# A hybrid decoder step: eight groups of page numbers loaded earlier, and a new order of work from the sixth projection item on

**Profile.** How to read it: one execution, slowest core, us unless ns; L and a number is a source line. 1 busy time by engine, 2 the same in 40 slices (tenths; PEclk the granted TensorE clock), 3 DMA queues, 4 the chain that set the end, 5 groups by cost and what they waited for, 6 DMA issues and landing times.

```text
span 552.4 us, 9724 instructions
## 1 busy us (share of the span) xinstructions
PE 501.7 (91%) x3667; PEld 416.6 (75%) x3667; DVE 330.2 (60%) x511; ACT 171.6 (31%) x252; POOL 85.6 (15%) x150
## 2 busy tenths in 40 slices
PE   6979999998899878697993699999999999999997
PEld 4557776776778756464941279799999999999996
DVE  2542388469768868877545447656656456644531
ACT  2301211722014523320204124564343343424330
POOL 6810000000123727735020000000000000000000
PEclk9999998999599979888997689999999999999999
DMA  9996495367127996977768897968465554555100
GB/s 295 336 313 239 135 283 173 137 166 249 44 75 244 323 362 202 366 263 244 232 213 293 276 297 237 297 192 262 154 199 182 181 201 134 173 171 188 63 10 30
DMA packets 98916, 116.49 MB, mean 211 GB/s; under 512 B 6301, under 2 KB 81262, under 8 KB 98854
## 3 DMA queue, kind: packets, MB, share of 16 engines
q1 hardware_dynamic: 96674, 110.71, 61.6%
q0 software_dynamic: 1744, 4.04, 2.5%
q10 hardware_dynamic: 452, 1.13, 0.6%
HBM read 113.04 MB, written 2.99 MB: 210 GB/s over the span
## 4 chain that ended last, share of the span: by engine, by line
PE 70%; DVE 15%; DMA 6%; ACT 3%; issue 3%; SPq 3%; ACTq 1%; DVEq 0%
PE bank L355 66%; DMA ring<-in_ada_w_dram 4%; DVE prod L946 3%; DVE s_all L1066 3%; SPq L270 1%; SPq L265 1%; DVE mats L946 1%; DVE cv L1149 1%; PE bank L411 1%; DMA ring<-in_cache_k_dram 1%; DMA ring<-in_cache_v_dram 1%; DVE smpT L946 1%; DVE cv L1151 0%; PE bank L913 0%; DVE smpT L1091 0%
## 5 line engine op out<-in xcount | busy, mean ns | idle before, releaser
L355 PE MATMUL bank<-a_hi,w_part 128*128 128x264 f32 x832 | 154.9, 287 | 1.0 <-DVE a_lo L1474 0.7
L355 PEld LDWEIGHTS bank<-a_hi,w_part 128*128 128x128 f32 x832 | 130.5, 190 | 4.8 <-issue 4.2
L946 DVE TENSOR_TENSOR w_part<-ring,w_part 128x2048 fp32r<-128x2048 f32 (+1 forms) x36 | 80.3, 2232 | 76.6 <-ACT w_part L1726 76.5
L355 PE MATMUL bank<-a_lo,w_part 128*128 128x264 f32 x416 | 118.8, 285 | 0.0
L1726 ACT ACTIVATE w_part<-ring 128x2048 fp32r<-128x2048 f32 (+1 forms) x36 | 67.2, 1869 | 70.9 <-PE bank L355 69.0
L355 PE MATMUL bank<-hT,ring 128*128 128x264 f32 x352 | 84.7, 400 | 0.2 <-ACT proj L1565 0.2
L355 PEld LDWEIGHTS bank<-a_lo,w_part 128*128 128x128 f32 x416 | 79.3, 191 | 0.1
L355 PEld LDWEIGHTS bank<-hT,ring 128*128 128x128 f32 x352 | 68.1, 196 | 14.6 <-issue 2.8
L355 PE MATMUL bank<-hid_hi,w_part 128*128 128x264 f32 x352 | 64.9, 285 | 0.0
L355 PEld LDWEIGHTS bank<-hid_hi,w_part 128*128 128x128 f32 x352 | 54.5, 188 | 0.1
L355 PE MATMUL bank<-hid_lo,w_part 128*128 128x264 f32 x176 | 49.7, 282 | 0.0
(11 more groups left out here) (357 smaller groups left out, 589.5 us busy)
## 6 DMA issues: line engine op xcount, KB each, us to landing
ring<-in_ada_w_dram SPq DMA_DIRECT2D x24, 1024.0 KB, 10.4
ring<-in_cache_k_dram SPq DMA_DIRECT2D x64, 256.0 KB, 3.6
ring<-in_w_in_dram SPq DMA_DIRECT2D x11, 1024.0 KB, 5.4
ring<-in_cache_v_dram SPq DMA_DIRECT2D x44, 256.0 KB, 3.2
ring<-in_w_gate_dram SPq DMA_DIRECT2D x11, 1024.0 KB, 5.2
ring<-in_w_up_dram SPq DMA_DIRECT2D x11, 1024.0 KB, 5.1
ring<-in_w_down_dram SPq DMA_DIRECT2D x8, 1024.0 KB, 5.2
ring<-in_w_down_dram SPq DMA_DIRECT2D x4, 768.0 KB, 4.9
```

Source lines behind the costliest of these rows:

```text
L355: return pe.matmul(out, lhsT, rhs, start=start, stop=stop, skip_group_check=True)
L946: return v.tensor_tensor(out, a, b_, op)
```

**Old kernel.**

- time, median of 3 runs (lowest to highest): 554.95 us (554.78 to 556.34)
- time of the profiled execution: 554.2 us
- span of the profiled execution: 552.4 us
- busy: TensorE matmul, VectorE, ScalarE, GpSimd: 501.7, 330.2, 171.6, 85.6 us
- mean granted clock of TensorE: 0.943
- DMA: 116.49 MB, mean 211 GB/s
- longest waits of SyncE's queue for a matmul before page transfers (line 270): 67.4 us in 8 waits

**Computes.**

```python
mod = (jax.nn.silu(c) @ ada_w + ada_b)[:, None, :]
sh1, sc1, g1, sh2, sc2, g2 = jnp.split(mod, N_MOD, axis=-1)
h = rms_norm(x, norm1_w) * (1 + sc1) + sh1
proj = h @ w_in
...
past_k = cache_k[l][page_table].reshape(DB, n_pages * PAGE_SIZE, ATT_HEADS, HEAD_DIM)
past_v = cache_v[l][page_table].reshape(DB, n_pages * PAGE_SIZE, ATT_HEADS, HEAD_DIM)
...
y_pool, pool_new = pool_mixer(u_pool, pool_buf, pos0, pool_w, pool_scale)
y_att = moba_attention(q_a, k_all, v_all, pos0).reshape(B, L, ATT_W)
o_c, S_new = gated_delta_rule(q_c, k_c, v_c, g, beta, S0.astype(jnp.float32))
...
mix = jnp.concatenate([y_pool, y_att, y_dn], axis=-1)
x = x + g1 * (mix @ w_out)
h2 = rms_norm(x, norm2_w) * (1 + sc2) + sh2
x = x + g2 * ((jax.nn.silu(h2 @ w_gate) * (h2 @ w_up)) @ w_down)
```

**Patch.** Before the main loop of SyncE's queue, a table names eight items that stand around the first value item (from four items ahead of it on). Behind each of them the queue now reads the four page numbers of one of the last eight value items, which are kept in 32 registers until that item is issued. The order of the work is another from the sixth projection item on: projection item 6 stands behind key item 6, projection item 0 behind key item 8, adaLN item 5 ahead of key item 11, the Z stages are spread, and near the end XD and MX stand ahead of F0 and V4, and V7 behind PA1.

```diff
--- before.py
+++ after.py
@@ -83,11 +83,11 @@
 
 
 
-    ORDER = ("W1 W2 QS W7 K0 CEXT W8 K1 QSUM W9 K2 QNORM W10 BA CONV AB W3 DSUM K3 Z6 W4 DNORM KSUM K4 GN W5 K5 GC "
-             "GBC KNORM ROWS KK KR W6 K6 VR TI A4 W0 K7 KROW L1 K8 M1 VROW N1 L2 K9 M2 N2 K10 TAILS L3 S0 M3 N3 B4 T0 "
-             "K11 A5 L4 S1 M4 N4 B5 S2 L5 T1 O0 T2 A6 K12 S3 B6 M5 O1 S4 A7 T3 O2 K13 N5 S5 B7 T4 O3 A8 K14 L6 OQ M6 "
-             "S6 B8 UA T5 O4 A9 K15 B9 O5 POOL XB OWN S7 UB DMAX XC Z3 UC Z15 T6 T7 DEXP O6 O7 UD V0 V1 V2 V3 F0 V4 "
-             "XD MX MW0 V5 V6 MW1 PA0 V7 VE PA1 PA2 VT PA3 MD").split()
+    ORDER = ("W1 W2 QS W7 K0 CEXT W8 K1 QSUM W9 K2 QNORM W10 BA CONV AB W3 DSUM K3 W4 DNORM KSUM K4 GN W5 K5 GC GBC "
+             "KNORM ROWS KK KR K6 W6 Z3 VR K7 TI A4 KROW L1 K8 M1 W0 N1 K9 L2 VROW M2 N2 L3 TAILS K10 S0 M3 B4 Z3 N3 "
+             "T0 A5 K11 L4 S1 M4 B5 N4 S2 L5 T1 A6 T2 K12 S3 B6 M5 O0 O1 S4 O2 A7 T3 K13 N5 B7 Z3 S5 T4 O3 A8 OQ K14 "
+             "L6 B8 M6 S6 UA O4 T5 K15 A9 B9 Z3 O5 Z6 POOL UB XB OWN DMAX S7 XC UC Z6 T6 T7 DEXP O6 UD V0 O7 V1 V2 V3 "
+             "XD MX F0 V4 MW0 V5 V6 MW1 PA0 PA1 V7 VE VT PA2 PA3 MD").split()
     ORDER = [(st.rstrip("0123456789"), int("0" + st.lstrip("ABCDEFGHIJKLMNOPQRSTUVWXYZ"))) for st in ORDER]
     for st, n in ORDER:
         if st == "W":
@@ -258,11 +258,17 @@
 
         before = {it: turns[n - RING] for n, it in enumerate(turns) if n >= RING}
 
+        held = {}
+
+        def page_numbers(eng, item, part):
+            _, (q, hf) = item
+            first = q * NPG + hf * PGI
+            return [eng.value_load(table[0:1, first + k:first + k + 1], min_val=0, max_val=NPHYS - 1) for k in part]
+
         def load_pages(eng, item, part):
 
-            kind, (q, hf) = item
-            first = q * NPG + hf * PGI
-            pages = [eng.value_load(table[0:1, first + k:first + k + 1], min_val=0, max_val=NPHYS - 1) for k in part]
+            kind = item[0]
+            pages = held.pop(item) if item in held else page_numbers(eng, item, part)
             if item in before:
                 eng.wait_ge(*released[before[item]])
             s = place[item][0]
@@ -2014,8 +2020,14 @@
             ahead(("wout", 1), ("v", (6, 0)))
             room = {("v", (0, 0)): f"proj{2 * win_order[-1] + 1}", ("v", (0, 1)): "P161", ("v", (1, 0)): "kc",
                     ("v", (1, 1)): "u1", ("wout", 0): f"S{H - 1}"}
-            for it in taken:
+            last_values = [it for it in taken if it[0] == "v"][-8:]
+            at_first = taken.index(("v", (0, 0)))
+            load_behind = dict(zip(taken[at_first - 4:], last_values))
+            for n, it in enumerate(taken):
                 kind, i = it
+                if n and taken[n - 1] in load_behind:
+                    soon = load_behind[taken[n - 1]]
+                    held[soon] = page_numbers(sp, soon, range(PGI))
                 if it == ("k", (0, 0)):
                     sp.wait_ge(sem("table_in"), 16)
                 if it in room:
```

**Predicted.** The prediction took a full transfer ring to bound the key stretch and the issuing queue, reading page numbers, the value stretch: 554.95 - 3 - 5 = about 547 us, range 541 to 552.

**Outcome.** New time over old: 0.9858, so faster.

| | before | after |
|---|---|---|
| time, median (lowest to highest) | 555.64 us (554.78 to 556.92) | 549.04 us (546.05 to 551.6) |
| ratio to before, 95% interval | 1 | 0.9858 (0.982 to 0.9897) |
| profiled execution: time, span | 554.2, 552.4 us | 549.02, 547.2 us |

By the measured ratio the kernel is 1.4% faster; the medians lie 6.6 us, or 1.2%, apart. A ratio here is measured with its interval and is not the quotient of the two medians; the two differ by up to 0.3%.

A forecast was written before the change was run, and what follows sets the result against it.

The forecast's parts named there:

- the key stretch: From 140 us on, a full ring nearly stops transfers, which then catch up; the new order was to save 3 us.
- the value stretch: Near the last value matmuls the issuing queue limits; page numbers in registers cut 4.3 us an item to 2.1, saving 5 us.
- key item 7 is loaded before the idle stretch: At 140 to 161 us: with key item 6 before projection item 6, key item 7 reuses an earlier slot.
- About the time of one 1 MB item: Size given to the new order's gain: 3 us, one 1 MB item at 334 GB/s, as the same bytes must pass.
- adaLN item 5 comes before key item 11: After the nearly empty stretch: this move was counted within the 3 us taken for the new order.
- The 11.92 us: After the nearly empty stretch: time for an adaLN weight item to land, said to hold the chain.
- the 18 us of reads: Eight groups of page reads at 2.2 us each on the issuing queue, among key items of about 165 to 200 us.
- strongest counter-case: Page reads make the issuing queue the limit at 165 to 200 us: 10 us lost, 560 us; chance of slower 0.08.

**Why the prediction was right about the time and wrong about its halves.**

The forecast was 547 us from 554.95, 3 us of it for the key stretch and 5 us for the value stretch; measured were 549.04 us and a ratio of 0.9858 (0.982 to 0.9897). That the total came out is luck: what each half gave on balance was wrong, to opposite sides. The main cause of the gain is the new order, not the page numbers held in registers: with the new order alone and no reads ahead the kernel took 547.84 us, ratio 0.9846 (0.9767 to 0.9924), and with the reads ahead alone in the old order 559.15 us, ratio 1.0063 (1.0027 to 1.0099).

- **The key stretch, "key item 7 is loaded before the idle stretch": right, and the largest of the pieces that were tried.** In the old order the ring of five places stopped with key item 7 waiting for projection item 6's place; VectorE then idled 4.69 us for it, and what stood behind it in the issuing queue came later, in the end adaLN item 5. With projection items 6 and 0 moved behind key items 6 and 8 (and with that key item 7 ahead of adaLN item 4) and nothing else changed, VectorE no longer waited for key item 7, and the ratio was 0.9916 (0.9882 to 0.995). In the traces the gain appears where TensorE needs adaLN item 5: from the first head's probability turn to the second's 15.7 us in place of 18.5. The stretch without transfers itself stayed in the whole change (46 GB/s against 14).
- **"About the time of one 1 MB item", 3 us: too small for the order.** Moving the projection items alone gave about 4.7 us, and the whole order about 8.6 us (0.0154 of 555.83; 4.2 to 13.0 by the interval). The term that was mis-sized left out what the same string moves besides: filler matmuls (stages Z, which add up to 24 in both strings but stand at other places) and work near the end. By the traces some 5 us lie outside the two moves that were named. Where they come from was not taken apart on the chip and is not shown.
- **"adaLN item 5 comes before key item 11": no gain by itself.** With that move alone the ratio was 0.9998 (0.9967 to 1.003): VectorE then waited 3.45 us for the pages of key item 11, and TensorE 5.13 us for VectorE. As long as the queue as a whole was late, the order only chose which consumer waited. The 11.92 us that the prediction read in the chain are the time to land; TensorE idled 1.3 us for that item.
- **The value stretch, 5 us: the mechanism and the size were right, the net was not.** With the page numbers in registers the last sixteen issues took 10.20 us in place of 14.77, and the stretch from the first value matmuls to the last sum shrank by 5.4 us in the old order (38.1 to 32.7) and by 4.4 us in the new one (38.0 to 33.6). What it gave was lost ahead of it.
- **The failed step is the sum, in which the 18 us of reads placed among the key items cost nothing.** The prediction named this cost as its strongest counter-case and priced it at 10 us lost against 5 gained, with a chance of 0.08 for slower. In the old order just that happened: 9.6 us more in the key stretch (91.7 against 82.1), and adaLN item 5 alone kept TensorE waiting 8.49 us. In the new order the queue has more slack there: between 166 and 235 us it waited 24.0 us in all with the order alone, 12.3 us in the kernel before, and 11.1 us both in the whole change and with the reads ahead alone. So the cost is smaller: 2.8 us (80.1 against 77.3), with VectorE waiting 3.59 us for key item 11.
- **So the two errors cancelled, and that is luck**: the order was worth more than 3 us, the reads ahead about nothing on top of it. The whole change and the order alone can't be told apart by their intervals.

One piece stays open. In the profiled execution of the whole change the stretch from the block products to the first value matmuls took 25.4 us, against 20.1 us with the order alone, at a clock of 0.59 between 260 and 276 us. Of what was lost in that execution against the 4.4 us gained in the value stretch, these 5.3 us are the larger part, beside the 2.8 us in the key stretch. In the old order this stretch took 22.2 us with and without the reads. Whether the reads ahead bring the low clock about in the new order or whether it differs from one execution to the next was not tried; nor was a place for the reads further back, where the queue waits for a free place of the ring anyway (17.0 us before the issue at 289.21).

The Trainium skill (Perfetto Trace Analysis, What "DMA-bound" means) says that a kernel bound by the queue that issues transfers shows solid DMA slices on that queue's track. This case does not agree: in the value stretch before the change sixteen issues of mostly 0.33 us are spread over 14.77 us, so the track is not solid with them. Between the items the chain of waits shows reads of page numbers, about 0.55 us each, and with these gone the issues took 10.20 us.

**What to carry to other kernels.**

Price an instruction moved to another time by the queue's slack at the new place, not only by the wait that it leaves: reads that saved 5.4 us in one stretch cost 9.6 us in another because the same queue was the limit there too. Where a ring stops, ask which item stands first behind the stop: here a key item that was wanted at once took the place of weights that could be used later, and this was worth 0.8%. And take a change of two parts apart even when the forecast of the sum comes true: here one part made all the gain.

**What the runs showed that was not expected.**

Matmuls on the identity that only fill time were not free here. At the same place, before the last probabilities are turned, the kernel before ran 30 of them, as the trace counts, from its timeline:

```profile
270.44 3.62 PE L355 MATMUL bank<-ident 128*128 128x128 f32 x30
```

and the kernel with the new order alone 12, behind other short groups of 6:

```profile
261.24 0.94 PE L361 MATMUL bank<-ident 128*128 128x128 f32 x6
...
266.63 1.60 PE L361 MATMUL bank<-ident 128*128 128x128 f32 x12
```

The 2.0 us between 3.62 and 1.60 are nearly the 2.1 us by which that kernel is shorter between the block products and the first value matmuls; the clock was 1.00 in both from 260 us to the end of these groups. Smaller pieces nearly cancel beside it: another 6 fillers and a product of the delta rule (0.4 us) are gone from this stretch, while the turn behind the fillers takes longer. The new order as a whole has no fewer fillers; they stand elsewhere. In the profiled execution of the whole change, with the same 12, the same kind of matmuls ran at the lower of the two clock levels (1.2 GHz, against 2.4):

```profile
262.34 0.63 PE L361 MATMUL bank<-cv,x_nat 64*64 64x1 f32 x16
262.90 1.56 PE L361 MATMUL bank<-ident 128*128 128x128 f32 x6
264.39 1.02 PE L361 MATMUL bank<-cv,x_nat 64*64 64x1 f32 x16
```

Six of them take 1.56 us in place of 0.94. Ahead of the fall TensorE had worked through the same short groups, without a long pause, as with the order alone, where the clock did not fall. So fewer fillers did no harm in one execution; whether they were missed in the other is not shown.
